# The order of modulation blocks and projection units at the head of a diffusion layer

**Profile.** The page is one execution under the profiler, slowest core; times in us unless marked ns, Lnnn a source line. Parts: engine busy times, 40 slices in busy tenths (PEclk is TensorE's granted clock), DMA queues, the critical chain, the costliest instruction groups (busy, mean ns, idle before and its releaser), DMA issues.

```text
span 1635.3 us, 16927 instructions
## 1 busy us (share of the span) xinstructions
PE 1388.4 (85%) x6688; PEld 615.2 (38%) x6689; DVE 549.2 (34%) x927; ACT 126.7 (8%) x198; POOL 73.9 (5%) x22
## 2 busy tenths in 40 slices
PE   4989999998999977598787788997999786899963
PEld 2334444344444454342232133243453331444421
DVE  2104479962365255113221221231113211202315
ACT  0001200202310010000000000000000000000000
POOL 1000000440000006000000000000000000000000
PEclk7899999999999988799887889998999877999977
DMA  9996877653999389999999999999977999996993
GB/s 371 390 398 212 305 286 293 243 206 114 383 372 415 125 344 402 419 424 423 423 424 423 425 423 424 424 423 424 424 321 290 424 424 423 423 424 229 394 423 158
DMA packets 107139, 584.43 MB, mean 357 GB/s; under 512 B 13811, under 2 KB 16075, under 8 KB 47836
## 3 DMA queue, kind: packets, MB, share of 16 engines
q1 hardware_dynamic: 96640, 562.07, 85.5%
q10 hardware_dynamic: 10460, 21.85, 3.5%
HBM read 580.67 MB, written 3.21 MB: 357 GB/s over the span
## 4 chain that ended last, share of the span: by engine, by line
PE 57%; DMA 33%; DVE 3%; issue 3%; SPq 1%; POOL 1%; ACT 0%; DVEq 0%; ACTq 0%; POOLq 0%
PE bank L705 21%; DMA late<-in_w_e_down_dram 16%; PE bank L1012 12%; PE bank L1025 7%; DMA ring<-in_w_e_gate_dram 7%; DMA late<-in_w_e_up_dram 5%; PE bank L948 3%; PE bank L989 3%; DMA ring<-in_w_e_up_dram 3%; PE bank L644 2%; DMA ring<-in_w_in_dram 2%; PE bank L1052 1%; SPq L295 1%; DMA ring<-in_w_mod_dram 1%; PE bank L1086 1%
## 5 line engine op out<-in xcount | busy, mean ns | idle before, releaser
L1012 PE MATMUL bank<-ring,work 128*32 128x512 f32 (+2 forms) x1536 | 313.6, 686 | 90.6 <-DMA ring<-in_w_e_up_dram 36.8
L705 PE MATMUL bank<-ring,hT 128*128 128x512 f32 x768 | 339.7, 602 | 8.0 <-DMA ring<-in_w_in_dram 4.7
L705 PEld LDWEIGHTS bank<-ring,hT 128*128 128x128 f32 x768 | 147.0, 193 | 197.4 <-issue 193.4
L1012 PEld LDWEIGHTS bank<-ring,work 128*32 128x32 f32 (+2 forms) x1536 | 83.4, 130 | 303.8 <-issue 160.9
L989 PE MATMUL bank<-work,arena 128*128 128x128 f32 x1088 | 136.8, 287 | 4.4 <-DVE work L1452 4.4
L989 PEld LDWEIGHTS bank<-work,arena 128*128 128x128 f32 x1088 | 132.0, 202 | 21.1 <-issue 14.9
L1207 DVE SCALAR_TENSOR_TENSOR arena<-work,late,arena 128x256 f32<-128x256 f32 x240 | 95.9, 476 | 0.0
L1025 PE MATMUL bank<-ring,work 128*32 128x512 f32 (+2 forms) x512 | 89.1, 595 | 0.0
L1172 DVE SCALAR_TENSOR_TENSOR work<-ring,late,work 128x2048 f32<-128x2048 f32 x30 | 70.0, 2379 | 29.6 <-DMA ring<-in_w_mod_dram 29.6
L1499 DVE COPY work<-bank 128x512 f32<-128x512 f32 x11 | 7.6, 692 | 196.5 <-PE bank L1012 196.5
L1464 DVE COPY work<-bank 128x512 f32<-128x512 f32 x68 | 47.0, 691 | 78.7 <-PE bank L989 78.7
(11 more groups left out here) (248 smaller groups left out, 897.0 us busy)
## 6 DMA issues: line engine op xcount, KB each, us to landing
ring<-in_w_mod_dram SPq DMA_DIRECT2D x96, 1024.0 KB, 8.7
ring<-in_w_e_gate_dram SPq DMA_DIRECT2D x96, 1024.0 KB, 22.4
ring<-in_w_e_up_dram SPq DMA_DIRECT2D x96, 1024.0 KB, 23.9
ring<-in_w_e_down_dram SPq DMA_DIRECT2D x64, 1024.0 KB, 26.0
ring<-in_w_in_dram SPq DMA_DIRECT2D x40, 1024.0 KB, 5.1
hT<-in_w_e_down_dram SPq DMA_DIRECT2D x32, 1024.0 KB, 26.6
late<-in_w_e_down_dram SPq DMA_DIRECT2D x32, 1024.0 KB, 27.2
ring<-in_w_out_dram SPq DMA_DIRECT2D x16, 1024.0 KB, 11.4
```

The source lines that it names most:

```text
L705: last = mm(ps[bank[k]][:, :], hT[:, kt, g * P:(g + 1) * P], ring[:, n % SLOTS, i * 1024 + hf * BANK:i * 1024 + (hf + 1) * BANK], start=(k ...
L1012: last = mm(ps[bank][at:at + rows, :], XT[:, kt, 0:rows], buffer(i % DEEP)[:, k * 1024 + hf * BANK:k * 1024 + (hf + 1) * BANK], start=(i < ...
```

**Old kernel.**

- time, median of 3 runs: 1638.21 us (1637.0 to 1639.56)
- span of the profiled execution: 1635.3 us
- PE busy: 1388.4 us, 85%
- DMA queue of the weights: 562.07 MB, 85.5% of the span
- DMA rate, 20 to 100 us: 387 to 393 GB/s, DMA engines busy throughout
- DMA rate, 140 to 160 us: 173 GB/s
- PE busy, 80 to 100 and 100 to 120 us: 18.47 and 16.24 of 20 us
- PE busy, 140 to 370 us: all of it
- columns of block 3 on PE: 127.49 to 129.18 us

**Reference program.**

```python
def _layer(x, cond, s0_f, s0_b, w_mod, b_mod, mixer_w, ln1_g, ln1_b, ln2_g, ln2_b, moe_w):
    mod = (cond @ w_mod + b_mod)[:, None, :]
    sh1, sc1, g1, sh2, sc2, g2 = jnp.split(mod, 6, axis=-1)
    m, s_f, s_b = _mixer(x * (1 + sc1) + sh1, s0_f, s0_b, *mixer_w)
...
def _mixer(h, s0_f, s0_b, w_in, w_gate_up, b_gate, gla_norm_g, w_dw, b_dw, conv_ln_g, conv_ln_b, w_out):
    bsz, t, _ = h.shape
    proj = h @ w_in
```

**Modification.** The ring and PE take the units in the order: block 0, unit 0, block 1, units 1 and 2, block 2, units 3 and 4, block 3, units 5, 6 and 7. The columns of block qb + 1 are made right after its modulation matmuls, ahead of unit 2 qb + 1. One count on which DVE waits follows from that.

```diff
@@ -315,11 +315,10 @@
-            first_mod(0)
-            for qb in range(1, NQ):
+            for qb in range(NQ):
                 first_mod(qb)
-                wide_pass(win2, PASS_COL[0], (2 * qb - 2, 2 * qb - 1))
-            wide_pass(win2, PASS_COL[0], (6, 7))
+                wide_pass(win2, PASS_COL[0], (2 * qb - 1, 2 * qb) if qb else (0,))
+            wide_pass(win2, PASS_COL[0], (7,))
@@ -722,13 +721,13 @@
             for qb in range(NQ):
+                pe.wait_ge(h_dve, 4 * qb + 4)
+                pe.wait_ge(h_act, 4 * qb + 4)
+                wide_pass(bank0, (2 * qb,))
                 if qb < NQ - 1:
                     first_mod(qb + 1)
-                pe.wait_ge(h_dve, 4 * qb + 4)
-                pe.wait_ge(h_act, 4 * qb + 4)
-                wide_pass(bank0, (2 * qb, 2 * qb + 1))
-                if qb < NQ - 1:
                     mod_columns(qb + 1)
+                wide_pass(bank0, (2 * qb + 1,))
@@ -1111,7 +1110,7 @@
             def part_out(qb, s):
-                dve.wait_ge(used, (10 * qb - 2 if qb else 0) + 4 * (s + 1))
+                dve.wait_ge(used, (10 * qb - 1 if qb else 0) + 4 * (s + 1))
```

**Estimate beforehand.** The weight stream was taken to bound the front. The first pass would end at 141.1 to 143 us against 146.83, 4 to 5.7 less; 4.8 off 1638.2 gave 1633.4 us, range 1629.5 to 1638.

**Outcome.** The edit cost 0.52% of the run time.

The changed kernel takes 1644.18 us (median of 4 runs, 1644.08 to 1647.35) against 1637.93 us (4 runs) for the kernel before: ratio 1.0052, 95% interval 1.0040 to 1.0065. The medians are 6.3 us apart; the ratio says 8.5, with 6.6 to 10.6 as its interval. Its span is 1645.5 us against 1635.3.

The account below looks back on a forecast made before the run.

Parts of the forecast that it names:

- The step that failed: Behind the last modulation unit: PE has almost no gap from the first pass's end at 146.83 us, so that end moves everything.
- the sum: Head of the kernel: last modulation unit at 116.5 us, matmuls 117.6, copy and columns 120.5, three units 141.1 or 143.
- The head itself: First `w_in` pass on PE: ends at 141.1 us, or 143 if the clock falls, against 146.83 before.
- the end of the last modulation matmuls: Last modulation block on PE: its unit lands at 116.5 us and its matmuls end at 117.6.
- Copy and columns: Right after the last modulation matmuls: copy to SBUF exposed, about 1 us; copy and columns done by about 120.5 us.
- The three last units: `w_in` units left on PE behind the last modulation unit: run from about 120.5 to 141.1 us, or 143 at a falling clock.
- the 1.9 us allowed for a falling clock: End of the first pass: 143 us in place of 141.1 if PE's clock falls.
- The late 17th unit: Ring wrap near 58 us: unit waits for the first `w_in` unit's slot; transfer 4 to 5 us, stream slips about 4.5.
- The rival for slower: Late 17th unit drains the queue, PE waits cold 3 us per block, stream slips 12 us: about 1642 us; slower chance 0.07.

**Why the prediction was wrong.**

The prediction was 1633.4 us with a range of 1629.5 to 1638; the kernel took 1644.2.

**The main cause.** The new order brings the refill of the ring and ACT's small loads together. PE takes the last modulation block in one go, at 113.1 to 120.2 us, and so frees eight slots within 7 us; the weight queue issues 8 MB (114.2 to 120.9) just ahead of the small loads that ACT issues from 122.3 and that PE needs right after the first `w_in` pass. Before, the same refill was over at 112.7 and these loads came at 129.4, 16.7 us behind it in place of 1.4. They landed at 155.4, 33 us after the first was issued, where they had needed at most 17.4 us in the kernel before; PE sat idle for 12.7 us and lost 2.0 more at the lower clock (0.54 of full speed granted at 155 to 160 us). That is the trace of an execution that took some 3 us more than the median. With the weight stream held until these loads had landed, and ACT's copy of the narrow product put ahead of its next loads, the same order took 1633.18 us against 1636.97, ratio 0.9972. So the loss comes from the two ways in which the stream got into the way of ACT's queue, by late landings and by long issues. Whether all of the gain that is then left belongs to the order is argued, not run: the two edits were not tried on the kernel before, but its trace shows only 2.0 us of PE waiting between 120 and 190 us, for the scaling of block 3, so they had no wait to take there.

**The step that failed** is the statement that from the end of the first pass on "PE has almost no gap, so its end moves everything behind it". It took the absence of a wait in the old trace for slack. In the old trace the tap transposes came without a wait because their loads, issued at 129.4, met only the tail of the stream: at 130 to 140 us the DMA engines moved 204 GB/s, and 407 after the change. The trough and the loads stood in the same place by the old order. Nothing in the sum asked what, besides weights, PE needs at 143 us, and what would be beside it in the queues. The end of the first pass did come 4.1 us earlier, but the second pass started 10.6 us later (165.06 against 154.47).

**The head itself came out right, in part by luck.** The first pass was forecast to end at 141.1 us, or at 143 if the clock fell, and ended at 142.75, against 146.83. Inside that sum the end of the last modulation matmuls was put at 117.6 us, by counting units of the stream, and came at 120.2. The ring, and through it PE, was the limit there: the last modulation unit stands in the slot of a `w_in` unit that PE finishes only at 113.1, so it was issued at 113.19 and landed 5.6 us later, at 118.8, where the sum had 116.5. In the meantime the stream had nothing to move (64 GB/s at 113 to 114 us). Copy and columns, put at 2.9 us, took 1.9, with no wait of PE for the copy. The three last units took 20.85 us, at full clock (1.00 granted from 120 to 140 us), so the 1.9 us allowed for a falling clock were not needed. 2.5 us too little and 1.0 too much: that the end still lies inside 141.1 to 143 is owed to the allowance for a clock that did not fall.

**The late 17th unit** of the ring, which takes the slot of the first `w_in` unit, was foreseen and measured close to its estimate: PE finished with that slot at 57.95, and the new unit landed at 63.2 us, 5.2 us after its issue, for an estimate of 4 to 5. The engines moved 269 GB/s at 40 to 60 us against 393, which is 6 us of the stream where 4.5 were expected. It is not what made the kernel slower. With the first step of the order left out, so that both first modulation blocks stand ahead of the first `w_in` unit, the stream ran at 394 GB/s there (and lost most of the same bytes at 60 to 100 us), and the kernel still took 1642.05 us against 1636.97; and with both waits taken away the late unit was still there and the kernel was faster.

**The rival for slower**, PE cold and waiting for the stream at every block with some 1642 us as its time, happened at one block only: between 85 and 92 us PE waited 4.3 us in all for units, and the pair behind took 16.1 us at a clock that was still 0.50 of full up to 100 us. The measured time lies near 1642, but the kernel was slower for a reason that the prediction had not named.

**What the other runs add.** With the stream held but the copy left behind the loads of the state and the router, PE's first wait was gone and a second of 9.1 us took its place: 1643.68 us against 1637.45. With the small loads issued at 97 us PE waited 7 us for the last modulation unit: 1643.12. With the columns made after the second unit the loads were issued at 127.8, nearly as before, and PE still waited 6.0 us: 1644.05. In these three the gate matmuls started between 182 and 183 us, against 175.3 before, 185.9 in the changed kernel and 169.4 with both waits gone.

**What to carry to other kernels.**

A load that shows no wait in a trace may be living in a trough of the main stream. Before an order is changed, list every small load whose consumer lies just behind the change, note how busy the DMA engines are between its issue and its landing, and ask whether the new order fills that stretch. When a consumer empties a ring in one go, the refill comes as a burst; what counts is how soon behind it the small loads are issued. Hold the units that are not needed next behind the small loads that are, and let an engine finish the work that others wait for before it issues more loads.

**What the runs showed of the hardware.**

The time from ACT's first small issue to the landing of the last load that PE or the held stream waited for followed what the weight queue had issued beside them. With the stream held it was 13.3 us with three 1 MB units beside them and 16.4 us with five. With the stream not held and eight units issued, it was 33.1 us when the small loads came 1.4 us behind the eighth, 26.7 us when they came 3.3 us behind it (the order without its first step, where the eight took 11.9 us to issue), and 23.3 us when they came 9.5 us behind it (columns made late). In the kernel before, 16.7 us behind it and with two more units issued in between, it was at most 17.4 us.

The Trainium skill, page "DMA: Bandwidth & Descriptors", section "Queues, rings and completion order", says that each DMA engine takes turns between the queues that have work for it and changes only at the end of a packet. The landing times fit that, if a queue of many small packets waits for a large one at each turn; no run here looks at single packets, and what the rows below count as packets need not be what the page calls one, so it stays an explanation that fits.

Issuing was not free either. The issue of one 448 KB load held ACT's queue for 4.66 us in the kernel before, 3.58 us with the stream held, and 13.90 us in the changed kernel. The issue of the second 64 KB router load took 4.55 us before, and 13.84 us when the held units of the stream had been released together just ahead of it. ACT's copy of the narrow product, which stands behind that issue in program order, had its input ready at 150.3 us and ran at 160.9.

ACT's loads are dearer than their bytes. From 120 to 160 us after the change, the page of the DMA queues reads (packets, MB, share of 16 engines):

```profile
q1 hardware_dynamic: 2254, 10.61, 67.0%
q10 hardware_dynamic: 5656, 2.26, 22.2%
```

ACT's queue (q10) took 8.9 us of all engines (0.222 of 40 us) for 2.26 MB; at the rate of the weights, 10.61 MB in 26.8 us, it would have been 5.7 us.
